# A chunked delta-rule loop turned: gram first, late products between the early copies, values transposed into another PSUM bank, queries loaded apart from keys

## The chip, the cores and the metric

One core of one Trainium2 chip runs the whole program. The metric is the device time of one execution in microseconds; the kernel before has a median of 3756.2 us over three runs (3753.5 to 3761.08).

## What is computed

The reference is one layer of a diffusion backbone: modulated RMSNorm, an input projection, two groups of heads (gated DeltaNet and HGRN2, both scanned forward and backward), an output projection and a squared-ReLU MLP. The change touches the gated DeltaNet scan alone: 8 heads of width 64, two directions, 2304 positions in 36 chunks of 64. Cut to what matters:

```python
kb = k * beta[..., None]
m = einsum('bhnid,bhnjd->bhnij', kb, k) * dec_strict
a = m + eye(CHUNK)
u = triangular_solve(a, v * beta[..., None])
w = triangular_solve(a, kb * exp(gam)[..., None])
qk = einsum('bhnid,bhnjd->bhnij', q, k) * dec_incl
def step(s, xs):
    v_new = u_c - w_c @ s
    o = qd_c @ s + qk_c @ v_new
    s = gl_c * s + kd_c.T @ v_new
    return s, o
```

## The kernel before

The program runs in stages, one after another: norms and modulation, the input projection, the DeltaNet scan (`phase_gdn`), the HGRN2 scan, and the merge, output projection and MLP. Between stages all engines meet at a barrier, so a stage's length adds to the total.

`phase_gdn` computes both directions and all 8 heads of a chunk together: a tile has 128 partitions (two heads of 64) by 2 x 4 x 64 elements. The triangular solve is done by building the inverse of the 64x64 matrix, block by block, in levels. The first level (blocks of 2) is elementwise; five further levels (here 0 to 4) each take these steps:

- `product(l)` on TensorE: two groups of 16 small matmuls (the inverse so far, transposed, and its product with the matrix), into both banks of a PSUM pair; a group is the 16 matmuls that one helper call issues;
- `take(l)` on ScalarE: a copy of both banks to SBUF;
- `grown(l)` on TensorE: one group that multiplies the two copies;
- `grow_block(l)` on VectorE: a predicated copy of the new blocks into the inverse, after which the next level's product may start.

Levels 0 and 1 are computed for chunk n ("early", in PSUM pair `pa`, SBUF tiles `tt`, `nn`, `txs`), while chunk m = n - 1 finishes levels 2 to 4 ("late", in pair `pc`, tiles `tt2`, `nn2`, `txs2`). `product(2)` and `take(2)` still belong to the early side; `late_grown(2)` picks up their result. Copies on ScalarE hand `tt`, `nn` and the masked attention matrix `am` to the late side (`hand_tt`, `hand_nn`, `keep_am`, the last into the one tile `amb`).

The other TensorE steps are `gram` (keys by keys and keys by queries, two groups), `kv` (keys and values transposed, two groups, into both banks of `pd`), `ks` and `qs` (keys and queries by the state), `tz` (inverse by residual), `kdvn` (state update) and `amvn` (attention by new values, into `pb` bank 0). On VectorE `decay` (lines 1470, 1473) makes the first inverse level `tt` and the matrix `nn` from the gram, and `attend` (1479) makes `am`; GpSimd adds a diagonal to `tt` (1424) before `product(0)` may start. `residual`, `keys`, `residual_end`, `carried`, `state` and `output` are the VectorE parts of the recurrence. SyncE loads `grow` (decays), `kqa` (keys and queries for the gram) and `kqvb` (keys, queries, values for the rest).

The order of the work is written out by hand: each engine has a `body` for iteration n, of which `steps` issues number 0 and the last two on their own and the 34 between in a hardware loop. Each step waits on semaphores whose wanted values are worked out from the loop register by `at(...)`. An engine issues in order, so a waiting step holds up all steps behind it. On TensorE the body is, in the loop:

```python
late_grown(2); gram(); late_product(3); ks(); kv(); late_grown(3)
product(0); late_product(4); qs(); grown(0); late_grown(4)
product(1); tz(); grown(1); kdvn(); product(2); amvn()
```

## Time and profile before

| | |
|---|---|
| median of three runs | 3756.2 us (3753.5 to 3761.08) |
| the profiled execution | 3754.0 us, of which the traced span is 3752.1 us |
| TensorE busy over the span | 3278.8 us, 87% |
| VectorE, ScalarE, GpSimd busy | 53%, 44%, 45% |
| mean granted TensorE clock | 0.932 of full speed |
| the DeltaNet scan in the trace | from 1064 to about 1684 us |

In the profile, times are microseconds from the start of the span. PE is TensorE's matmuls, PEld its weight loads, DVE VectorE, ACT ScalarE, POOL GpSimd, SP SyncE; SPq is the issue of DMAs on SyncE's queue. L1470 is line 1470 of the kernel before. Each fp32 matmul shows as two records, so a group of 16 stands as x32. Buffer numbers and trailing digits are left out of names: `g_tt` stands for `tt` and `tt2`, `g_txs` for both copies, `g_o` for `o` and `o1`, `g_s` for `s` and `s1`. Helpers issue the matmuls, so L1105, L1095 and L1085 name a helper and the tiles tell the step.

### The profile page before, as it was taken

Reading aid. Unit: us, or ns where it says so; the run is one execution under the profiler, and the core shown is the slowest. Engines: PE = TensorE matmul, PEld = TensorE weight load, DVE = VectorE, ACT = ScalarE, POOL = GpSimd, SP = SyncE. Lnnn points to the kernel's source line nnn. Section 1 sums busy time; section 2 is a strip of 40 time slices with the busy share of each in tenths; the row PEclk is TensorE's granted clock in tenths of the full one; section 3 lists DMA queues with packets and bytes.
Section 4 is the critical chain, followed back from the end, with each engine's and each line's share of the span. In section 5 each row is a group of like instructions: output and inputs, shape, how many; then the busy total and the mean of one; then the engine's idle time right before and its main releaser. Section 6 shows DMA issues by size and latency. Waiting matters only on the chain. (4 is left out here: it accounts for less than half of the span.)

```text
span 3752.1 us, 114458 instructions
## 1 busy us (share of the span) xinstructions
PE 3278.8 (87%) x49145; PEld 2743.2 (73%) x49145; DVE 1992.7 (53%) x2896; ACT 1644.7 (44%) x2381; POOL 1696.6 (45%) x1364
## 2 busy tenths in 40 slices
PE   6899999999968888875767657999999999999998
PEld 3677888888857777765666526878878887787877
DVE  5488511111015555545666667565565556656575
ACT  5566422433125555542444424564454453323243
POOL 0211222333025555523666246546646656556564
PEclk8899999999979999985787768999999999999999
DMA  5133433353233333325332374766665566645453
GB/s 200 48 67 74 101 90 99 108 146 115 70 93 118 117 117 117 117 81 128 102 104 79 137 250 171 238 227 191 199 230 194 185 230 231 240 169 214 179 224 124
DMA packets 438348, 555.94 MB, mean 148 GB/s; under 512 B 119788, under 2 KB 355664, under 8 KB 413656
## 3 DMA queue, kind: packets, MB, share of 16 engines
q1 hardware_dynamic: 411936, 514.10, 42.8%
q10 hardware_dynamic: 20536, 21.58, 1.7%
q0 software_dynamic: 5632, 16.78, 1.5%
q8 instruction: 180, 2.95, 0.3%
q14 instruction: 64, 0.52, 0.0%
HBM read 354.42 MB, written 197.97 MB: 147 GB/s over the span
## 5 line engine op out<-in xcount | busy, mean ns | idle before, releaser
L3008 PE MATMUL o_pg<-o_t_hi,o_s_hi 128*128 128x512 f32 x2016 | 794.1, 394 | 49.2 <-ACT o_part L3055 14.4
L3010 PE MATMUL o_pg<-o_t_lo,o_s_hi 128*128 128x512 f32 x2016 | 790.1, 392 | 0.0
L3011 PE MATMUL o_pg<-o_t_hi,o_s_lo 128*128 128x512 f32 x2016 | 789.9, 392 | 0.0
L600 PE MATMUL p_pg<-h_hi,p_whi 128*128 128x512 f32 (+1 forms) x1384 | 532.3, 385 | 9.5 <-DVE p_wlo L827 9.5
L600 PE MATMUL p_pg<-h_hi,p_wlo 128*128 128x512 f32 (+1 forms) x1384 | 520.0, 376 | 0.0
L600 PE MATMUL p_pg<-h_lo,p_whi 128*128 128x512 f32 (+1 forms) x1384 | 519.8, 376 | 0.0
L3008 PEld LDWEIGHTS o_pg<-o_t_hi,o_s_hi 128*128 128x128 f32 x2016 | 382.0, 190 | 141.0 <-DVE o_s_lo L3215 37.7
L3011 PEld LDWEIGHTS o_pg<-o_t_hi,o_s_lo 128*128 128x128 f32 x2016 | 381.7, 189 | 80.6
L3010 PEld LDWEIGHTS o_pg<-o_t_lo,o_s_hi 128*128 128x128 f32 x2016 | 382.1, 190 | 78.1
L3215 DVE TENSOR_TENSOR o_s_lo<-o_raw,o_s_hi 128x512 fp32r<-128x512 f32 x288 | 268.0, 933 | 198.7 <-ACT o_s_hi L3044 198.5
L600 PEld LDWEIGHTS p_pg<-h_hi,p_whi 128*128 128x128 f32 x1384 | 262.8, 190 | 61.1 <-DVE p_wlo L827 9.8
L600 PEld LDWEIGHTS p_pg<-h_lo,p_whi 128*128 128x128 f32 x1384 | 262.8, 190 | 51.3 <-issue 5.5
L600 PEld LDWEIGHTS p_pg<-h_hi,p_wlo 128*128 128x128 f32 x1384 | 262.4, 190 | 47.2
L3044 ACT ACTIVATE o_s_hi<-o_raw 128x512 fp32r<-128x512 f32 x288 | 179.9, 625 | 227.2 <-PE o_pg L3011 216.4
L3215 DVE TENSOR_TENSOR o_s_lo<-o_mix,o_s_hi 128x512 fp32r<-128x512 f32 x216 | 213.4, 988 | 123.7 <-ACT o_s_hi L3044 123.6
L2941 POOL TENSOR_TENSOR o_xf<-o_xf,o_part 128x512 f32<-128x512 f32 x90 | 158.3, 1759 | 252.3 <-DVE o_part L3205 206.8
L808 ACT ACTIVATE p_y<-p_pg 128x512 f32<-128x512 f32 (+1 forms) x108 | 96.6, 894 | 379.1 <-PE p_pg L600 293.4
L674 POOL TENSOR_SCALAR p_macc<-p_mw,sc 128x512 f32<-128x512 f32 x8 | 13.7, 1710 | 532.2 <-PE p_pg L620 530.2
L3044 ACT ACTIVATE o_s_hi<-o_mix 128x512 fp32r<-128x512 f32 x216 | 135.4, 627 | 214.0 <-PE o_pg L3011 200.1
L2924 POOL TENSOR_TENSOR o_mix<-o_raw 128x512 f32<-128x512 f32 x72 | 100.4, 1395 | 194.8 <-DVE o_s_lo L3215 135.2
L1925 PE MATMUL b_pf<-b_qp,b_ks 64*64 64x32 f32 x3072 | 145.8, 256 | 48.8 <-ACT b_ax L2040 31.8
L1925 PEld LDWEIGHTS b_pf<-b_qp,b_ks 64*64 64x64 f32 x3072 | 137.8, 179 | 55.8 <-issue 53.5
(331 smaller groups left out, 6516.8 us busy)
## 6 DMA issues: line engine op xcount, KB each, us to landing
o_raw<-in_w_mlp SPq DMA_DIRECT2D x32, 1024.0 KB, 6.4
scr_f<-o_xf SPq DMA_DIRECT2D x64, 512.0 KB, 8.0
o_raw<-scr_f SPq DMA_DIRECT2D x32, 1024.0 KB, 5.4
scr_w<-o_pre SPq DMA_DIRECT2D x16, 1792.0 KB, 7.0
o_t_raw<-scr_w SPq DMA_DIRECT2D x28, 1024.0 KB, 4.7
g_kqvb<-scr_kqv SPq DMA_DIRECT2D x72, 384.0 KB, 3.4
o_xf<-scr_x SPq DMA_DIRECT2D x22, 1024.0 KB, 7.8
p_raw<-in_w_in SPq DMA_DIRECT2D x38, 512.0 KB, 5.8
```

Source lines behind the costliest of these rows:

```text
L600: last = nc.tensor.matmul(pg[0:m, bank, 0:n], w[:, q, k, 0:m], h[bank][:, k, :], start=(k == 0 and j == 0), stop=(k == KT - 1 and j == 2))
L674: nc.gpsimd.tensor_scalar(macc[:, :], w, sc, None, ALU.mult).then_inc(m_part, 1)
L808: last = nc.scalar.activation(put(yrow[u]), src, f)
L1925: nc.tensor.matmul(pf[x, g, h, 0:HD // 2], ks[g][p][lo, h, x], ahead, start=True, stop=True)
L2924: nc.gpsimd.tensor_tensor(mix[:, 0], a21, a22, ALU.add).then_inc(mixed, 1)
L2941: nc.gpsimd.tensor_tensor(t, t, part[:, src], ALU.add).then_inc(x_added, 1)
L3008: nc.tensor.matmul(out, s_hi[:, q, k, :], t_hi[:, q, k, :], start=(not more and k == 0), stop=False, skip_group_check=more)
L3010: nc.tensor.matmul(out, s_hi[:, q, k, :], t_lo[:, q, k, :], start=False, stop=False, skip_group_check=more)
L3011: last = nc.tensor.matmul(out, s_lo[:, q, k, :], t_hi[:, q, k, :], start=False, stop=(k == 3), skip_group_check=more)
L3044: nc.scalar.activation(s_hi[:, q], operand(i, q), ACT.Copy).then_inc(s_hi_ready, 1)
L3215: dve.tensor_tensor(s_lo[:, q], operand(i, q), s_hi[:, q].bitcast(F32), ALU.subtract).then_inc(s_lo_ready, 1)
```

## The change

`gram` and the VectorE steps `decay` and `attend` of chunk n + 1 move to the end of body n, so every early level of a body starts at its top with `product(0)`. `late_product(3)`, `ks` and `late_grown(3)` stand between the early products and copies. `late_grown(2)` becomes `handed_grown` and `late_block(2)` becomes `handed_block`, both at the end of the body of their own chunk. `kv` also moves there, and its values go into `pb` bank 1 instead of `pd` bank 1; `state` and `output` of chunk m wait for it as well. `amvn` now stands before `kdvn`. `keep_am` moves from the top of ScalarE's body n + 1 to the end of body n. On GpSimd the two products that wait for ScalarE's exponentials (`masked`) move behind the state's scaling. The load of keys, queries and values is split: `load_kvb` (keys and values, two runs per partition) waits for `ks`, `load_qb` (queries) for `qs`; the store of the output moves one body later on SyncE.

```diff
@@ sync @@
-                def load_kqvb(i, n):
+                def load_kvb(i, n):
                     for g in range(2):
-                        src = e.skqv[:, ds(chunks(i, n)[g], 1)]
-                        sp.dma_start(kqvb[:, g].rearrange("p (c j) a t -> p c (j a t)", c=1),
-                                     src.rearrange("p c j t -> p c (j t)")).then_inc(kqvb_in, 16)
+                        src = e.skqv[:, ds(chunks(i, n)[g], 1)].rearrange("p c (j a) t -> p (c j) (a t)", a=PAIRS)
+                        sp.dma_start(kvb[:, g].rearrange("p j a t -> p j (a t)"), src[:, 0::2]).then_inc(kvb_in, 16)
+
+                def load_qb(i, n):
+                    for g in range(2):
+                        src = e.skqv[:, ds(chunks(i, n)[g], 1), PAIRS:2 * PAIRS]
...
-                    if i is not None or 0 < n < NCH:
-                        sp.wait_ge(qs_done, at(i, n, 1, 0))
+                    if i is not None or n > 1:
+                        store(i, n - 2)
                     if i is not None or n < NCH:
-                        load_kqvb(i, n)
-                    if i is not None or n:
-                        store(i, n - 1)
+                        if i is not None or n:
+                            sp.wait_ge(ks_done, at(i, n, 1, 0))
+                        load_kvb(i, n)
+                        if i is not None or n:
+                            sp.wait_ge(qs_done, at(i, n, 1, 0))
+                        load_qb(i, n)
@@ tensor @@
                     def kv():
+                        pe.wait_ge(kvb_in, at(i, n, 32, 32))
                         pe.sem_inc(go, 1)
-                        turn(side(pd, 0), chan(kqvb, 0), 1)
-                        turn(side(pd, 1), chan(kqvb, 2)).then_inc(kv_turned, 1)
+                        turn(side(pd, 0), chan(kvb, 0), 1)
+                        turn(side(pb, 1), chan(kvb, 1)).then_inc(kv_turned, 1)
...
                     def amvn():
                         pe.wait_ge(amb_ready, at(i, m, 1, 1))
+                        pe.wait_ge(vn_ready, at(i, m, 1, 1))
...
-                    if c:
-                        late_grown(2)
-                    if a:
-                        gram()
-                    if c:
-                        late_product(3)
-                        ks()
-                        kv()
-                        late_grown(3)
                     if a:
                         product(0)
                     if c:
-                        late_product(4)
-                        qs()
+                        late_product(3)
                     if a:
                         grown(0)
                     if c:
-                        late_grown(4)
+                        ks()
+                        late_grown(3)
                     if a:
                         product(1)
                     if c:
-                        tz()
+                        late_product(4)
                     if a:
                         grown(1)
                     if c:
-                        kdvn()
+                        qs()
+                        late_grown(4)
                     if a:
                         product(2)
                     if c:
+                        tz()
+                    if pre:
+                        gram(i, n + 1)
+                    if c:
                         amvn()
+                        kdvn()
+                    if a:
+                        kv()
+                        handed_grown()
@@ scalar @@
                     def keep_am():
-                        act.wait_ge(am_ready, at(i, m, 1, 1))
-                        if i is not None or m:
-                            act.wait_ge(amvn_done, at(i, m, 1, 0))
+                        act.wait_ge(am_ready, at(i, n, 1, 1))
+                        if c:
+                            act.wait_ge(amvn_done, at(i, n, 1, 0))
...
@@ vector @@
+                def attend(i, n):
+                    dve.wait_ge(ei_ready, at(i, n, 1, 1))
+                    if i is not None or n:
+                        dve.wait_ge(amb_ready, at(i, n, 1, 0))
...
                     def state():
                         dve.wait_ge(kdvn_done, at(i, m, 1, 1))
+                        if a:
+                            dve.wait_ge(kv_turned, at(i, n, 1, 1))
...
                     if c:
-                        late_block(2)
+                        keys()
                     if a:
-                        decay()
-                        attend()
+                        grow_block(0)
                     if c:
                         residual()
                         late_block(3)
-                        keys()
                         residual_end()
                     if a:
-                        grow_block(0)
+                        grow_block(1)
                     if c:
+                        carried()
                         late_block(4)
-                        carried()
+                    if pre:
+                        decay(i, n + 1)
+                        attend(i, n + 1)
                     if a:
-                        grow_block(1)
+                        handed_block()
                     if c:
                         state()
                         output()
```

Two places show how the instructions stand. The first is TensorE at the loop's top. Before, from the top to the first product of the early side (`g_pa<-cst,g_tt` and `g_pa<-g_tt,g_nn` are a `product`, `g_pc<-g_txs` a `late_grown`, `g_kqa` the gram):

```order
L1000 ISA
L1085 MATMUL g_pc<-g_txs 64x64 x16
L1185 ISA
L1085 MATMUL g_pa<-g_kqa 64x64 x32
L1211 REGISTER_ALU
L1212 REGISTER_ALU
L1105 MATMUL g_pc<-cst,g_tt 64x64 x16
L1095 MATMUL g_pc<-g_tt,g_nn 64x64 x16
L1235 REGISTER_ALU
L1085 MATMUL g_pb<-g_s,g_kqvb 64x64 x16
L1105 MATMUL g_pd<-cst,g_kqvb 64x64 x32
```

With the change, from `tz` (`g_pb<-g_z,g_tt`) to the end of the loop, behind whose branch `product(0)` stands:

```order
L1125 MATMUL g_pb<-g_z,g_tt 64x64 x16
L1193 REGISTER_ALU
L1195 REGISTER_ALU
L1095 MATMUL g_pa<-g_kqa 64x64 x32
L1136 MATMUL g_pb<-g_vn,g_amb 64x64 x16
L1147 MATMUL g_pd<-g_vn,g_kd 64x64 x16
L1243 REGISTER_ALU
L1115 MATMUL g_pd<-cst,g_kvb 64x64 x16
L1115 MATMUL g_pb<-cst,g_kvb 64x64 x16
L1095 MATMUL g_pc<-g_txs 64x64 x16
L1000 REGISTER_ALU
L1000 COMPARE_AND_BRANCH
```

Between the gram and the next `product(0)` there stood a late product, `ks`, `kv` and `late_grown(3)`, six groups; there stand now `amvn`, `kdvn`, `kv` and `handed_grown`, five, and `handed_grown` is no longer ahead of the gram.

The second place is ScalarE at the end of the loop. Before, the last copies of the body and, past the branch, `keep_am`:

```order
L1360 ACTIVATE g_vn<-g_pb 128x512
L1353 REGISTER_ALU
L1356 ACTIVATE g_tt<-g_tt 128x512
L1331 REGISTER_ALU
L1332 ACTIVATE g_txs<-g_pa 128x1024
L1000 REGISTER_ALU
L1000 COMPARE_AND_BRANCH
L1342 ACTIVATE g_amb<-g_am 128x2x128
```

With the change `take(2)` stands ahead of the copy of the new values, and the three copies of `keep_am` close the body:

```order
L1346 ACTIVATE g_txs<-g_pa 128x1024
L1373 REGISTER_ALU
L1374 ACTIVATE g_vn<-g_pb 128x512
L1367 REGISTER_ALU
L1370 ACTIVATE g_tt<-g_tt 128x512
L1356 ACTIVATE g_amb<-g_am 128x2x128
L1357 ACTIVATE g_amb<-g_am 64x2x128
L1358 ACTIVATE g_amb<-g_am 64x2x128
L1000 REGISTER_ALU
L1000 COMPARE_AND_BRANCH
```

`keep_am` has moved from behind `take(2)` of one body to behind `hand_tt`, and it waits for the `amvn` of the same body.

## Rows read from the trace of the kernel before

**Rows 1.** Page, part 1: busy time, share of the span, instructions

```profile
PE 3278.8 (87%) x49145; PEld 2743.2 (73%) x49145; DVE 1992.7 (53%) x2896; ACT 1644.7 (44%) x2381; POOL 1696.6 (45%) x1364
```

**Rows 2.** Windows: the scan; one body (stretch, length, busy by engine, clock, DMA)

```profile
1064.00:1684.00 620.00, 493.65 (x27678) 459.40 (x27678) 335.55 (x691) 334.52 (x481) 303.12 (x361) 0.95 0.35 109
1389.24:1404.89 15.65, 13.16 (x784) 12.30 (x778) 9.27 (x19) 9.16 (x14) 8.41 (x10) 1.00 0.37 117
```

**Rows 3.** Line 1470 (`decay`): all instances; timeline, the third and last (start, length)

```profile
L1470 DVE TENSOR_TENSOR g_tt<-g_pa,g_c1e x36: 690/692/693, 1082.6 to 1641.2; 128x512 f32<-128x512 f32 x36
...
1124.02 0.69 DVE L1470 TENSOR_TENSOR g_tt<-g_pa,g_c1e 128x512 f32<-128x512 f32 x1
...
1641.23 0.69 DVE L1470 TENSOR_TENSOR g_tt<-g_pa,g_c1e 128x512 f32<-128x512 f32 x1 [0.25 <-PE g_pa L1085]
```

**Rows 4.** Timeline of PE over one body (start, length; [idle before <- releaser])

```profile
1393.54 0.68 PE L1105 MATMUL g_pa<-cst,g_tt 64*64 64x64 f32 x32
...
1396.36 0.68 PE L1085 MATMUL g_pa<-g_txs 64*64 64x64 f32 x32
...
1397.99 0.69 PE L1105 MATMUL g_pa<-cst,g_tt 64*64 64x64 f32 x32 [0.19 <-DVE g_tt L1484]
...
1402.01 0.69 PE L1105 MATMUL g_pa<-cst,g_tt 64*64 64x64 f32 x32 [0.44 <-DVE g_tt L1484]
...
1402.96 0.68 PE L1126 MATMUL g_pb<-g_vn,g_amb 64*64 64x64 f32 x32
1404.40 0.69 PE L1085 MATMUL g_pc<-g_txs 64*64 64x64 f32 x32 [0.77 <-ACT g_txs L1332]
1404.89 1.14 PE L1085 MATMUL g_pa<-g_kqa 64*64 64x64 f32 x64
1406.25 0.69 PE L1105 MATMUL g_pc<-cst,g_tt 64*64 64x64 f32 x32 [0.23 <-DVE g_tt L1491]
...
1407.29 0.69 PE L1085 MATMUL g_pb<-g_s,g_kqvb 64*64 64x64 f32 x32
1407.78 1.14 PE L1105 MATMUL g_pd<-cst,g_kqvb 64*64 64x64 f32 x64
1408.71 0.69 PE L1085 MATMUL g_pc<-g_txs 64*64 64x64 f32 x32
1409.19 0.69 PE L1105 MATMUL g_pa<-cst,g_tt 64*64 64x64 f32 x32
```

**Rows 5.** Timeline of ACT, same body: `take(0)`, `take(2)`, `keep_am` (first and last copy)

```profile
1394.75 1.02 ACT L1332 ACTIVATE g_txs<-g_pa 128x1024 f32<-128x1024 f32 x1 [0.49 <-PE g_pa L1095]
...
1403.23 1.02 ACT L1332 ACTIVATE g_txs<-g_pa 128x1024 f32<-128x1024 f32 x1 [0.71 <-PE g_pa L1095]
1404.15 0.41 ACT L1342 ACTIVATE g_amb<-g_am 128x256 f32<-128x256 f32 x1
...
1405.00 0.41 ACT L1344 ACTIVATE g_amb<-g_am 64x256 f32<-64x256 f32 x1
```

**Rows 6.** Timeline of DVE, then of POOL: late blocks, `decay`, `attend`, the add

```profile
1393.82 0.74 DVE L1491 COPY_PREDICATED g_tt<-g_msk,g_pc 128x512 f32<-128x512 int32 x1 [0.66 <-issue]
...
1397.10 0.74 DVE L1484 COPY_PREDICATED g_tt<-g_msk,g_pa 128x512 f32<-128x512 int32 x1 [1.37 <-issue]
...
1406.14 0.69 DVE L1470 TENSOR_TENSOR g_tt<-g_pa,g_c1e 128x512 f32<-128x512 f32 x1
...
1407.35 0.68 DVE L1479 TENSOR_TENSOR g_am<-g_pa,g_ei 128x512 f32<-128x512 f32 x1
...
1406.91 1.28 POOL L1424 TENSOR_TENSOR g_tt<-g_tt,g_c 128x512 f32<-128x512 f32 x1 [5.59 <-DVE g_tt L1470]
```

**Rows 7.** Timeline of SP: one pair of `kqvb` loads; landing of all 72

```profile
1396.76 0.87 SPq L1032 DMA_DIRECT2D g_kqvb<-scr_kqv  x2
...
DMA to landing us min/median/max: 3.0/3.4/6.2
```

**Rows 8.** Timeline of PE in the last body: `kv` at half clock

```profile
1667.79 1.99 PE L1105 MATMUL g_pd<-cst,g_kqvb 64*64 64x64 f32 x64
```

More of the change, by code:

```diff
@@ L945, in phase_gdn @@
         glq = sb("g_glq", [P, NCH, 2 * PAIRS])
-        kqa, kqvb = sb("g_kqa", [P, 2, 2, PAIRS, CH]), sb("g_kqvb", [P, 2, 3, PAIRS, CH])
+        kqa, kvb, qb = sb("g_kqa", [P, 2, 2, PAIRS, CH]), sb("g_kvb", [P, 2, 2, PAIRS, CH]), sb("g_qb", [P, *W])
         grow = sb("g_grow", [P, *W])
@@ L1061, in body @@
                         load_kqa(i, n + 1)
-                    if i is not None or 0 < n < NCH:
-                        sp.wait_ge(qs_done, at(i, n, 1, 0))
+                    if i is not None or n > 1:
+                        store(i, n - 2)
                     if i is not None or n < NCH:
-                        load_kqvb(i, n)
-                    if i is not None or n:
-                        store(i, n - 1)
+                        if i is not None or n:
[4 more added lines that the diff above has]
+                        load_qb(i, n)
                 first()
                 body(None, 0)
-                with sp.Fori(0, NCH - 3) as i:
-                    body(i, 1)
+                body(None, 1)
+                with sp.Fori(0, NCH - 4) as i:
+                    body(i, 2)
                 for n in range(NCH - 2, NCH + 1):
                     body(None, n)
+                store(None, NCH - 1)
                 sp.wait_ge(o_out, 32 * NCH + 1)
@@ L1360, in vntake @@
                         nc.scalar.activation(vn[:, :, :, :], pb[:, :, 1], ACT.Copy).then_inc(vn_ready, 1)
+                    if a:
+                        take(0)
                     if c:
-                        keep_am()
                         late_take(3)
@@ L1368, in body @@
                     if a:
-                        take(0)
+                        take(1)
                     if c:
@@ L1373, in body @@
                         hand_nn()
-                        take(1)
+                        take(2)
                     if c:
@@ L1378, in body @@
                         hand_tt()
-                        take(2)
+                        keep_am()
                 steps(act, first, body)
@@ L1395, in seeds, with masked @@
                     nc.gpsimd.tensor_tensor(c1[:, :, :, :], wide(K_L1T), col(cola[:, Q_CN]), ALU.mult).then_inc(c_half, 1)
+                def masked(i, n):
                     pool.wait_ge(c_half, at(i, n, 1, 1))
@@ L1414, in first @@
                     seeds(None, 0)
+                    masked(None, 0)
                     pool.wait_ge(prep_a, 2)
@@ L1431, in body @@
                         nc.gpsimd.tensor_tensor(s1[:, :, :, :], s[:, :, :, :], col(glb[:, :, :]), ALU.mult).then_inc(s1_ready, 1)
+                    if pre:
+                        masked(i, n + 1)
                     if a:
@@ L1441, in _, with decay @@
                 prime(dve, o_ready)
+                def decay(i, n):
+                    dve.wait_ge(exp_ready, at(i, n, 1, 1))
+                    dve.wait_ge(kkq_done, at(i, n, 1, 1))
+                    dve.wait_ge(c1e_ready, at(i, n, 1, 1))
+                    if i is not None or n:
+                        dve.wait_ge(tt2_ready, at(i, n, 1, 0))
+                    dve.tensor_tensor(heads_first(tt), pa[:, :, 0], heads_first(c1e), ALU.mult).then_inc(tt_half, 1)
+                    if i is not None or n:
+                        dve.wait_ge(nn2_ready, at(i, n, 1, 0))
+                    dve.tensor_tensor(heads_first(nn), pa[:, :, 0], heads_first(ee), ALU.mult).then_inc(nn_ready, 1)
+                def attend(i, n):
+                    dve.wait_ge(ei_ready, at(i, n, 1, 1))
+                    if i is not None or n:
+                        dve.wait_ge(amb_ready, at(i, n, 1, 0))
+                    dve.tensor_tensor(heads_first(am), pa[:, :, 1], heads_first(ei), ALU.mult).then_inc(am_ready, 1)
                 def first():
```

71 lines of the change are left out of this document (33 added, 38 removed).

## The prediction

> **What bounds the kernel now.** I read the page's busy times first [rows 1], then the windows that cut the span at the scan's ends, then one body in the timelines of all engines. The page makes TensorE the busiest engine, at 87%, but that is an average over stages. The change touches the scan alone, 620 us long, and there TensorE is busy for 494 us; within one body it is busy for 13.16 of 15.65 us, at full clock [rows 2]. So neither it nor any other engine is full: a chain of waits sets the length of a body. The body is very regular. `decay` runs 36 times, and from its third to its last instance lie 33 bodies in 1641.23 - 1124.02 = 517.2 us [rows 3], 15.67 us each.
>
> The chain is read off TensorE's timeline, starting at `product(0)`, 1393.54 [rows 4]. `product(1)` starts 4.45 later, `product(2)` another 4.02, `late_grown(2)` another 2.39 (it waits for the copy), the gram 0.49, and the next `product(0)` 4.30: 15.65. Two of these pieces are longer than their own data need. In the first round, `grown(0)` starts 2.82 after `product(0)`, though `take(0)` ended at 1395.77, 2.23 after it [rows 5]: a late product and `qs` stood in front. In the last piece the add on GpSimd has finished `tt` at 1406.91 + 1.28 = 1408.19 [rows 6], but TensorE must first issue a late product, `ks`, `kv` and `late_grown(3)`, and comes to `product(0)` at 1409.19.
>
> **Small times used below.** A group starts 0.48 after the one before it, a pair 0.93 to 0.94 (`kv` to `late_grown(3)`), and ends 0.68 after its start [rows 4]. A product ends and its copy starts 1.21 to 1.22 after the product's start; the copy takes 1.02, and TensorE goes on 0.15 after its end (1404.25 to 1404.40) [rows 4, 5]. VectorE starts 0.06 after TensorE's end, its predicated copy takes 0.74, TensorE goes on 0.15 later, and a VectorE step starts about 0.08 before the one ahead of it has ended: 0.61 after the start of a step of 0.69, so I take 0.66 after that of a predicated copy [rows 4, 6]. The three copies of `keep_am` take 1405.41 - 1404.15 = 1.26 [rows 5].
>
> **The new body, from `product(0)` at 0.** *Early levels.* Only `late_product(3)`, over at 1.9, stands before `grown(0)`, which starts at 1.21 + 1.02 + 0.15 = 2.38; its block starts at 3.12 and `product(1)` at 4.01. `ks` and `late_grown(3)` fit in between (they end their issue by 3.9). This saves 0.44 of the first round. In the second round VectorE has `residual` at 3.78 and the late block at 4.39, done at 5.13, so `late_product(4)` starts at 5.28, its copy at 6.50, and `late_grown(4)` at 7.67. That one stands ahead of `product(2)`, which could go at 8.03 and goes at 8.15: 0.12 lost.
>
> *The gram.* It waits for `take(2)`, so it starts at 8.15 + 2.39 = 10.54, no longer behind a grown group (0.49 saved). `decay` can start when it ends, at 11.74, since the late block that stood before it is now behind; the add on GpSimd follows 0.77 later [rows 6] and ends at 13.79, so by the diagonal `product(0)` could start at 13.94. TensorE's own queue behind the gram (`amvn` 11.47, `kdvn` 11.95, `kv` 12.43, `handed_grown` 13.36) is free at 13.84.
>
> *The wait that is added.* `product(0)` also waits for `attend`, and `attend` overwrites `am`, so it waits until `keep_am` of the same body has copied it; `keep_am` overwrites `amb`, so it waits for this body's `amvn`. In the kernel before, these copies ran at the top of the body, far from anyone who waits. Now the chain is: `amvn` at 11.47, ended 12.15, `keep_am` 12.21 to 13.47, `attend` about 13.55 to 14.23 (0.08 is my choice for a hand-over from ScalarE to VectorE, between the 0.06 and 0.15 of the rows), `product(0)` at 14.38. This is later than the diagonal by 0.44 and sets the body: **14.4 us** in place of 15.67. What queues behind the waiting `attend` on VectorE is `handed_block`, `state` and `output`, ending near 16.1; `ks` needs them at 14.38 + 2.87 = 17.2, so they have 1.1 to spare. `state` also waits for `kv`, which ends near 13.6, before `state`'s turn. `masked` on GpSimd is needed by `decay` at 11.7, and nothing there runs later than 7.
>
> *Moves at no cost.* The value transposes write another bank in the same time, and the number of groups is unchanged. SyncE issues one pair of loads more, at most the 0.87 of the old pair [rows 7], hidden in its idle time; if that cover were gone, it would cost 0.87 a body. The loads of keys and values go out after `ks`, near 3.6, and `kv` needs them at 12.43; the second is issued half a microsecond after the first, so a landing of up to 7.9 us is hidden, and the pair before, with more bytes, took 3.4 and at most 6.2 [rows 7].
>
> *The loop's branch.* It now stands directly ahead of `product(0)`. Its price on TensorE is not seen: before, it lay in the 0.96 us between the issue of `amvn` (1402.96 + 0.48) and `late_grown(2)` (1404.40) [rows 4]. There are 14.38 - 13.84 = 0.54 us left to hide it. From below it costs nothing: on ScalarE, `keep_am` started 0.92 after `take(2)`, across the branch and while that copy of 1.02 was ending [rows 5]. From above it costs 0.96 - 0.54 = 0.42 a body. I take nothing, since the ScalarE row is the nearest to it. The Trainium skill (Advanced Engine Details and Errata, Control Flow Timing) gives a compare-and-branch about 108 ns; shown in full it would add 33 x 0.11 = 3.6 us and make the median 3718; no row here shows it on TensorE.
>
> *Ends of the scan.* The three bodies outside the 33 differ. The first two should each gain about 1 us as the others do. At the end, `handed_grown` of the last chunk stands behind `amvn`, `kdvn` and `kv`, where it stood behind nothing: 1.9 us of issue at full clock, and about double where the clock is low, as in the last body, whose `kv` took 1.99 [rows 8] in place of 1.14. Some of it is hidden by `take(2)`, and the last body loses its own `kv`. I take 2.5 lost, so the ends together lose 0.5.
>
> **Sum.** 33 x (15.67 - 14.4) = 41.9 saved, less 0.5: 41.4. Against the profiled execution's 3754.0 us (span 3752.1) this gives 3712.6. The median of the runs is 2.2 higher, so I predict **3715**. No later stage should change its length, as no instruction of it does.
>
> **Rivals.**
> 1. *The branch or its waits show at the loop's top.* At 0.42 a body, 14.8, the gain is 33 x 0.87 = 28.7, less 0.5: 3728. For: the cover shrinks from 0.96 to 0.54. Against: ScalarE hid it wholly.
> 2. *The `amb` wait does not bind* (`amvn` gets through earlier than I think), and the diagonal sets the body: 13.94, gain 33 x 1.73 = 57, time near 3700. Against: gram and `amvn` are in order on TensorE, and no row shortens the gram.
> 3. *The hand-overs of the new chain are longer than the old ones*: `amvn`, `keep_am`, `attend`, `product(0)` cross engines three times in a row, behind steps that each wait for two things. `late_product(3)`, which does so in the kernel before, started 0.23 after its releaser where others show 0.15 [rows 4]. It would take over 1 us a body to leave no gain, a time of 3749 to 3764. Against: each of the rows read is within 0.1 of the others.
> 4. *Slower: the split loads land too late.* They have runs a third as long, there are two more DMAs a body, and they queue on SyncE behind four loads of `grow`, the pair of `kqa` and the store. `kv` then holds `handed_grown`, which holds `product(0)`. It starts to cost at 7.9 + 0.54 = 8.4 us of landing, eats the whole gain at 8.4 + 1.27 = 9.7, and at twice the longest landing seen, 12.4, the body is 18.4 us and the kernel near 3846. Against: 6.2 was the longest of 72 [rows 7], and the DMA engines were busy for 0.37 of the time [rows 2]. The Trainium skill (DMA: Bandwidth & Descriptors, Rules for kernel authors) speaks against such a split: it wants many small transfers coalesced into one large one. By that rule this rival gets its chance; the DMA rows bear it out too little for more.
>
> **How the numbers follow.** Chances: my forecast with its small errors (body 14.15 to 14.65) 0.72; rival 1 or a share of it 0.12; rival 2 0.06; rival 3 0.07, of which half with a gain still over 0.2%; rival 4 0.03. My forecast's own range is 3707 to 3724. The range of 8 in 10 takes in most of rival 1: 3704 to 3729. A measurement of this kernel can tell about 0.2%, 7.5 us, from no change. Faster by more than that: 0.93; within it: 0.04; slower: 0.03.
>
> **What would show it.** Right: `decay` comes every 14.4 us; `attend` starts just after the last copy of `keep_am`, and `product(0)` 0.83 after `attend`; the first round is 4.0 and the second 4.1; VectorE's `decay` and GpSimd's add end some 0.4 before `product(0)`; all at full clock. Wrong: a gap in front of `product(0)` with nothing of `attend` before it (rival 1); `attend` following `decay` without a wait (rival 2); `kv` waiting for a DMA (rival 4); a clock below full in the loop; or stages after the scan of another length.

## The result, and the profile after

The changed kernel takes 3715.3 us (median of 4 executions, 3709.6 to 3717.9); the kernel before, on the same chip, 3754.9 (4 executions, 3749.3 to 3761.1). The ratio is **0.989**, with a 95% interval of 0.987 to 0.991. I had predicted 3715, with a range of 3704 to 3729. The profiled execution took 3716.2 us (span 3714.4, clock 0.934), 37.8 less than the profiled one before; I had predicted 41.4 less. So the level was hit and the gain was 3.6 us short; the level came out right partly because the kernel before had a lower median in this comparison.

A correction first. The part of my document before the prediction says that the values move to "`pb` bank 1", and the prediction that they "write another bank". That misreads the layout. The kernel's PSUM pair is `[P, 2, 2, 4, 64]`, and a *side* (keys or values) is its second dimension of 2, so a piece of each half of the pair and not one half of it. The values move from side 1 of pair `pd` to side 1 of pair `pb`. The kernel makes `state` and `output`, which read the other sides of these two pairs, wait for `kv_turned`; whether they have to is not tested. `product(0)` waits for `attend` because it overwrites both sides of `pa`, and `attend` reads side 1. The sum did not rest on the wrong words, since these waits were in it.

The page's busy times, then the windows view of the scan after the change (its stretch, length, busy time by engine PE, PEld, DVE, ACT, POOL, the granted clock, DMA share and GB/s). They answer to [rows 1, 2].

```profile
PE 3270.2 (88%) x49145; PEld 2739.1 (74%) x49145; DVE 1976.9 (53%) x2896; ACT 1644.0 (44%) x2381; POOL 1698.4 (46%) x1364
```

```profile
1064.00:1644.00 580.00, 491.35 (x27678) 459.65 (x27678) 324.28 (x691) 332.82 (x480) 302.53 (x360) 0.95 0.39 117
```

TensorE's matmuls are as busy as before; there is less time between them. `decay` is again the clock of the scan (timeline of DVE, start and length; the first, third, fourth and last of the 36), as in [rows 3]:

```profile
1079.77 0.69 DVE L1469 TENSOR_TENSOR g_tt<-g_pa,g_c1e 128x512 f32<-128x512 f32 x1 [4.87 <-POOL g_c1e L1415]
...
1121.31 0.69 DVE L1469 TENSOR_TENSOR g_tt<-g_pa,g_c1e 128x512 f32<-128x512 f32 x1 [4.92 <-PE g_pa L1095]
...
1138.64 0.69 DVE L1469 TENSOR_TENSOR g_tt<-g_pa,g_c1e 128x512 f32<-128x512 f32 x1 [2.68 <-PE g_pa L1095]
...
1601.53 0.69 DVE L1469 TENSOR_TENSOR g_tt<-g_pa,g_c1e 128x512 f32<-128x512 f32 x1 [2.73 <-PE g_pa L1095]
```

From the fourth to the last are 32 intervals in 462.89 us: **14.465 us** a body, where [rows 3] give 15.67. The interval from the third to the fourth, which holds the end of the hardware loop's first pass, is 17.33. The change once more, executed beside a later experiment, has the same body within 0.01 us, and 17.53 for that interval. The 33 intervals from the third on take 480.22 us against 517.21 before: 37.0 saved, which is nearly the whole gain. The scan from its first write to the start of the next stage went from 620.95 to 583.72 us (37.2 less); the time ahead of it is 3.1 shorter and the time behind it 2.7 longer, in stages that the change doesn't touch.

One body on TensorE (timeline of PE, after the change), from one `product(0)` to the next, cut to the steps on the path and those ahead of the next `product(0)`; it answers to [rows 4].

```profile
1387.10 0.69 PE L1115 MATMUL g_pa<-cst,g_tt 64*64 64x64 f32 x32 [0.39 <-DVE g_am L1478]
...
1389.49 0.69 PE L1095 MATMUL g_pa<-g_txs 64*64 64x64 f32 x32 [0.18 <-ACT g_txs L1346]
...
1391.13 0.69 PE L1115 MATMUL g_pa<-cst,g_tt 64*64 64x64 f32 x32
...
1395.26 0.67 PE L1115 MATMUL g_pa<-cst,g_tt 64*64 64x64 f32 x32
...
1397.63 1.16 PE L1095 MATMUL g_pa<-g_kqa 64*64 64x64 f32 x64 [0.52 <-ACT g_txs L1346]
1398.58 0.68 PE L1136 MATMUL g_pb<-g_vn,g_amb 64*64 64x64 f32 x32
1399.05 0.67 PE L1147 MATMUL g_pd<-g_vn,g_kd 64*64 64x64 f32 x32
1399.52 0.68 PE L1115 MATMUL g_pd<-cst,g_kvb 64*64 64x64 f32 x32
1399.99 0.68 PE L1115 MATMUL g_pb<-cst,g_kvb 64*64 64x64 f32 x32
1400.46 0.68 PE L1095 MATMUL g_pc<-g_txs 64*64 64x64 f32 x32
```

And the other engines at the end of the same body (timeline, all engines): `decay`, the first and last copy of `keep_am`, GpSimd's add on the diagonal, `attend`, `product(0)`.

```profile
1398.99 0.69 DVE L1469 TENSOR_TENSOR g_tt<-g_pa,g_c1e 128x512 f32<-128x512 f32 x1 [2.72 <-PE g_pa L1095]
...
1399.39 0.42 ACT L1356 ACTIVATE g_amb<-g_am 128x256 f32<-128x256 f32 x1 [0.90 <-PE g_pb L1136]
...
1399.77 1.28 POOL L1442 TENSOR_TENSOR g_tt<-g_tt,g_c 128x512 f32<-128x512 f32 x1 [2.03 <-DVE g_tt L1469]
...
1400.25 0.41 ACT L1358 ACTIVATE g_amb<-g_am 64x256 f32<-64x256 f32 x1
...
1400.76 0.69 DVE L1478 TENSOR_TENSOR g_am<-g_pa,g_ei 128x512 f32<-128x512 f32 x1 [0.48 <-ACT g_amb L1358]
...
1401.56 0.69 PE L1115 MATMUL g_pa<-cst,g_tt 64*64 64x64 f32 x32 [0.42 <-DVE g_am L1478]
```

Read it from the bottom. `product(0)` waited 0.42 for `attend`, `attend` waited 0.48 for the last copy of `keep_am`, and the first copy waited 0.90 for `amvn`. The add on the diagonal had ended at 1401.05, half a microsecond before `product(0)`. The waits view (us in total, times, longest) shows both new waits in nearly every body:

```profile
DVE g_am L1478 <- ACT g_amb L1358: 16.4, 34, 0.5
PE g_pa L1115 <- DVE g_am L1478: 13.9, 33, 0.4
```

### The profile page after: what moved, and what is told of

Same layout as the page of the kernel before. It is cut to its first block and busy times, and to the rows that moved or that the text cites. A ratio compares the mean times of both kernels' runs of the same rounds, so it can differ in the third digit from the quotient of the medians.

```text
span 3714.4 us, 114699 instructions
## 1 busy us (share of the span) xinstructions
PE 3270.2 (88%) x49145; PEld 2739.1 (74%) x49145; DVE 1976.9 (53%) x2896; ACT 1644.0 (44%) x2381; POOL 1698.4 (46%) x1364
## 5 line engine op out<-in xcount | busy, mean ns | idle before, releaser
L1346 ACT ACTIVATE g_txs<-g_pa 128x1024 f32<-128x1024 f32 x108 | 110.6, 1024 | 165.3 <-PE g_pa L1105 165.3
```

Of the source, the lines that this page charges most:

```text
L1346: nc.scalar.activation(txs[:, :, :, :, :], pa[:, :, :, :, :], ACT.Copy).then_inc(tx_ready, 1)
```

## Experiments

My theory (A in what was expected) was that one chain sets the body: early levels, gram, `amvn`, `keep_am`, `attend`, `product(0)`. The rivals were that the diagonal or TensorE's own queue sets it, that the place of the late work or of `kv` is free, and that the split loads matter. Most of the variants below were executed once. I give their time, but I judge by the intervals between the starts of `decay` in the loop ("body" below is their mean), which within one execution lie at most 0.08 us apart, except in the kernel with the doubled loop, while whole executions of one kernel spread over 8 us and more. The kernel before took 3745.5 us beside the first four, 3750.8 (median of 7) beside the next four, and 3748.8 and 3750.8 beside the last two.

### `kdvn` ahead of `amvn`

```diff
                     def kdvn():
+                        pe.wait_ge(vn_ready, at(i, m, 1, 1))
                         pe.wait_ge(o1_ready, at(i, m, 1, 1))
...
                     if c:
-                        amvn()
                         kdvn()
+                        amvn()
```

> kdvn stands before amvn again on TensorE; nothing else differs from the change. Theory A (the body is set by gram, amvn, keep_am, attend, product(0)): amvn starts one group, 0.48 us, later, and everything behind it: a body of 14.46 + 0.48 = 14.94 us, decay to decay, 33 x 0.48 = 16 us more in the scan. Rival B (the body is set by the diagonal: gram, decay, the add on GpSimd): unchanged at 14.46, since the order of amvn and kdvn is not on it. Rival C (TensorE's own queue behind the gram is the bound): unchanged too, since the queue is as long.

Measured: body 14.93 us, total 3730.1. TensorE's queue is as long as before, and yet the body grows by the 0.47 by which `amvn` is later. Timeline of DVE and of PE: `attend`, then `product(0)`.

```profile
1383.32 0.69 DVE L1479 TENSOR_TENSOR g_am<-g_pa,g_ei 128x512 f32<-128x512 f32 x1 [0.95 <-ACT g_amb L1359]
...
1384.11 0.69 PE L1115 MATMUL g_pa<-cst,g_tt 64*64 64x64 f32 x32 [0.89 <-DVE g_am L1479]
```

Both waits are longer by that amount (0.48 to 0.95, 0.42 to 0.89). The added wait on `amb` sets the body, and the swap of `amvn` and `kdvn` in the change is worth 0.47 us a body.

### `keep_am` in one copy

This kernel leaves out the swap of the partition halves in `keep_am`.

```diff
-                        nc.scalar.activation(amb[:, :, 0:2, :], am[:, :, 0:2, :], ACT.Copy)
-                        nc.scalar.activation(amb[halves(1), :, 2:4, :], am[halves(0), :, 2:4, :], ACT.Copy)
-                        nc.scalar.activation(amb[halves(0), :, 2:4, :], am[halves(1), :, 2:4, :], ACT.Copy).then_inc(amb_ready, 1)
+                        nc.scalar.activation(amb[:, :, :, :], am[:, :, :, :], ACT.Copy).then_inc(amb_ready, 1)
```

> keep_am is one copy of the whole tile (about 0.63 us) in place of three (1.26); it leaves out the swap of the two partition halves for half of the heads. Theory A: attend can start 0.63 earlier, but the diagonal then takes over, about 0.4 below: a body of 14.0 to 14.1 us, attend following decay with no wait on ScalarE, product(0) released by GpSimd's add. Rivals B and C: 14.46, unchanged.

Measured: body 14.21, total 3704.0. The direction is right, but the body stops 0.1 to 0.2 above what A gave. Timeline of all engines: the add, `attend`, `handed_grown`, `product(0)`.

```profile
1394.02 1.28 POOL L1440 TENSOR_TENSOR g_tt<-g_tt,g_c 128x512 f32<-128x512 f32 x1 [2.03 <-DVE g_tt L1467]
...
1394.45 0.68 DVE L1476 TENSOR_TENSOR g_am<-g_pa,g_ei 128x512 f32<-128x512 f32 x1
...
1394.70 0.68 PE L1095 MATMUL g_pc<-g_txs 64*64 64x64 f32 x32
...
1395.56 0.69 PE L1115 MATMUL g_pa<-cst,g_tt 64*64 64x64 f32 x32 [0.18 <-issue]
```

`attend` no longer waits. But `product(0)` starts 0.43 after `attend` ended and 0.26 after the add, and the view names no releaser. One group follows another 0.48 apart here, so TensorE was free at 1395.18, 0.38 before. Either a hand-over from GpSimd is slow or the loop's top is. The last two experiments take this up.

### `kv` back in its old place

`kv` stands behind `ks` again and puts the values into the old pair `pd`; `load_kvb` waits for `kv_turned`, `keys` on VectorE stands behind `late_block(3)` again, and `state` and `output` no longer wait for `kv`.

```diff
                         ks()
+                        kv()
                         late_grown(3)
...
-                        kv()
                         handed_grown()
...
-                        turn(side(pb, 1), chan(kvb, 1)).then_inc(kv_turned, 1)
+                        turn(side(pd, 1), chan(kvb, 1)).then_inc(kv_turned, 1)
```

> kv goes back to its old place (body n + 1, between ks and late_grown(3)) and its old PSUM pair (values beside keys in pd); keys() on VectorE stands behind late_block(3) again, the load of keys and values waits for kv, and state and output wait for kv no more. Theory A: behind the gram 0.94 us less is issued, which nothing waits for; between ks and late_grown(3) 0.94 more, where TensorE was free only until about 0.1 before product(1): product(1) starts about 0.7 to 0.9 later, a body of 15.1 to 15.4 us. Rival: the place of kv does not matter, as TensorE has over 1 us of idle time per body: 14.46.

Measured: body 15.17, total 3730.8. Timeline of PE: `product(0)`, `kv`, `product(1)`.

```profile
1384.94 0.75 PE L1115 MATMUL g_pa<-cst,g_tt 64*64 64x64 f32 x32 [1.37 <-DVE g_am L1478]
...
1388.35 1.14 PE L1115 MATMUL g_pd<-cst,g_kvb 64*64 64x64 f32 x64
...
1389.76 0.68 PE L1115 MATMUL g_pa<-cst,g_tt 64*64 64x64 f32 x32
```

`product(1)` comes 4.82 after `product(0)`, in place of 4.03: `kv` takes 0.94, of which 0.15 was free. The second round is 0.08 shorter (4.05 for 4.13). At the end of the body the missing `kv` only lengthens TensorE's wait for `attend` from 0.42 to 1.37. So in its new place `kv` is wholly hidden, and this move, with the change of PSUM pair that allows it, is worth 0.71 us of the 1.2.

### One load in place of two

The changed kernel with keys, queries and values in one load again (384 KB for each direction), issued behind `qs`. `load_kvb` loads all three here, into `kqvb`.

```diff
                         if i is not None or n:
-                            sp.wait_ge(ks_done, at(i, n, 1, 0))
+                            sp.wait_ge(qs_done, at(i, n, 1, 0))
                         load_kvb(i, n)
-                        if i is not None or n:
-                            sp.wait_ge(qs_done, at(i, n, 1, 0))
-                        load_qb(i, n)
```

> One load of keys, queries and values (384 KB per direction, one run of 3 KB per partition) behind qs, as before, with the rest of the change kept. Theory A: it is issued near 8.6 us after product(0), both DMAs by about 8.6 + 0.9, lands 3.4 later at about 12.5 and kv wants it at 12.4: the wait is 0 to 0.3 us, and since TensorE has 0.6 idle before product(0), the body stays 14.46 to 14.6; single bodies with a late landing are longer. Rival (without the split the loads bind): landing plus the queue on SyncE makes kv wait by over 1 us, the body is 15 us or more.

Measured: body 14.47, total 3713.5. The load is issued 7.8 us after `product(0)`, where the split one's first pair goes out at 3.7, and `kv` still starts right behind `kdvn`. The split bought nothing at this length of body, and did no harm either.

### `handed_grown` ahead of the gram

```diff
+                    if a:
+                        handed_grown()
                     if pre:
                         gram(i, n + 1)
...
                         kv()
-                        handed_grown()
```

> The late product that is handed over (32 matmuls, 0.48 us between the starts of its neighbours) stands ahead of the gram again, all else as in the change. Theory A, the chain of one body is early levels, gram, amvn, keep_am, attend, product(0), and all that stands on TensorE ahead of amvn delays it by its full length: gram and amvn start 0.48 us later, the body grows from 14.46 to 14.9 us, the total by 33 to 36 times 0.48, 16 to 17 us, to about 3731. Rival B, the gram's place does not matter since something behind it (the diagonal's add, the loop's top) sets the body: body 14.46, total about 3715. A little under A (14.8) would mean that part of the 0.48 falls in a gap in which the gram waited anyway for the diagonal's copy on ScalarE (0.52 us idle ahead of the gram in the change).

Measured: body 14.93, total 3731.2, with the waits for `keep_am` and `attend` at 0.48 and 0.89. Timeline of PE: the group, the gram, `amvn`.

```profile
1392.36 0.69 PE L1095 MATMUL g_pc<-g_txs 64*64 64x64 f32 x32 [0.52 <-ACT g_txs L1347]
1392.85 1.14 PE L1095 MATMUL g_pa<-g_kqa 64*64 64x64 f32 x64
1393.78 0.68 PE L1136 MATMUL g_pb<-g_vn,g_amb 64*64 64x64 f32 x32
```

Theory A holds: the group takes over the gram's wait of 0.52 and pushes all that follows back by its own 0.48. What the change took from in front of the gram it gained in full. (The prices of `kv`, of the swap and of this group, 0.71, 0.47 and 0.47, add up to more than the 1.21 that the change gained a body, since it also added a wait. Each is what undoing that move alone costs. The later `masked` and the later store were not tested by themselves.)

### `late_product(3)` ahead of `product(0)`

```diff
+                    if c:
+                        late_product(3)
                     if a:
                         product(0)
-                    if c:
-                        late_product(3)
```

> At the top of the body late_product(3) is issued ahead of product(0) instead of behind it; it waits for the block that VectorE makes behind attend. Theory A, the late products are free only because each stands behind the product of the level and runs while the other engines copy: ahead of it, this one delays product(0) by its own wait and its own length, some 1.3 us of wait and 0.5 to 1.0 us of matmuls, so the body becomes 15.8 to 16.4 us and the total 3763 to 3785, slower than the kernel before the change. Rival B, where in the body the late products stand makes no difference, the gain of the change is the gram's place alone: body 14.46, total about 3715.

Measured: body 16.20, total 3776.1: slower than the kernel before. Timeline of PE: the late group, then the early one.

```profile
1390.23 0.69 PE L1115 MATMUL g_pc<-cst,g_tt 64*64 64x64 f32 x32 [1.22 <-DVE g_tt L1517]
...
1391.18 0.68 PE L1115 MATMUL g_pa<-cst,g_tt 64*64 64x64 f32 x32
```

The same two products swapped cost 1.74 us a body. The late group waits 1.22 for a block that VectorE makes behind `attend`, and `product(0)`, which could have gone, waits with it.

### `keep_am` shared with VectorE

VectorE makes the first of the three copies between the two steps of `decay`, ScalarE only the two that swap halves.

```diff
-                        nc.scalar.activation(amb[:, :, 0:2, :], am[:, :, 0:2, :], ACT.Copy)
...
+                def keep_own(i, n):
+                    dve.wait_ge(am_ready, at(i, n, 1, 1))
+                    if i is not None or n:
+                        dve.wait_ge(amvn_done, at(i, n, 1, 0))
+                    dve.tensor_copy(amb[:, :, 0:2, :], am[:, :, 0:2, :]).then_inc(amo_ready, 1)
```

> VectorE makes the first of the three copies of keep_am, behind the first step of decay, and ScalarE only the other two; the same work, shared by two engines. Theory A, the added wait of the change (attend for keep_am) sets the end of the body: ScalarE is done 0.42 us earlier, attend starts 0.3 to 0.4 us earlier, and then the add on GpSimd that ends the diagonal (it ends 0.5 us ahead of product(0) in the change, and TensorE seems to take some 0.26 us behind it) is what product(0) comes after: body 14.2 us as with the single copy, total 8 to 10 us below the change, about 3706. Rival B, the copy on VectorE pushes attend back by as much as ScalarE gains, since VectorE has to wait for amvn too: body 14.46 or a little above, total 3715 to 3722.

> The change itself once more, beside the sharing of keep_am on the same chip. Theory A and every rival: body 14.46 us, 0.989 of the kernel before (within 0.987 to 0.991), about 40 us faster.

Measured over four executions each, on one chip: shared 3701.9 us (3697.1 to 3705.0), the change 3710.7 (3705.0 to 3719.5), the kernel before 3750.8. Ratios to the kernel before: **0.987** (0.985 to 0.988) and **0.989** (0.987 to 0.991). The intervals overlap, so the totals alone hardly part the two; the bodies do, 14.20 against 14.46, as theory A had it. The change came out as expected, 40 us faster than the kernel before; the shared version is 8.8 us below it, with 8 to 10 expected, though its 3701.9 is 4 us under the 3706 that I wrote. It is the fastest version that computes the whole result. Timeline of all engines at the end of a body of the shared version:

```profile
1396.32 0.41 ACT L1357 ACTIVATE g_amb<-g_am 64x256 f32<-64x256 f32 x1 [0.90 <-PE g_pb L1136]
...
1396.53 0.28 DVE L1467 COPY g_amb<-g_am 128x256 f32<-128x256 f32 x1
...
1397.33 0.68 DVE L1487 TENSOR_TENSOR g_am<-g_pa,g_ei 128x512 f32<-128x512 f32 x1
...
1397.39 0.68 PE L1095 MATMUL g_pc<-g_txs 64*64 64x64 f32 x32
...
1398.21 0.69 PE L1115 MATMUL g_pa<-cst,g_tt 64*64 64x64 f32 x32
```

The copy takes 0.28 us on VectorE where it took 0.42 on ScalarE, and it fills time in which `attend` was waiting. `attend` waits for nobody now. `product(0)` starts 0.34 after TensorE was free (1397.39 + 0.48), as with the single copy.

### Two chunks in one pass of TensorE's loop

The shared version, with TensorE's loop holding two bodies, to take every second branch away. The other engines keep their loops.

```diff
-        def steps(eng, first, body):
+        def steps(eng, first, body, unroll=False):
...
+            if unroll:
+                with eng.Fori(0, NCH - 2, 2) as i:
+                    body(i, 1, True, True, True)
+                    body(i, 2, True, True, True)
...
-                steps(pe, first, body)
+                steps(pe, first, body, True)
```

> Built on the kernel with keep_am shared (e7, body 14.19 us). There product(0) starts 0.24 us behind the end of GpSimd's add and 0.34 us after TensorE has issued its last matmul, so either of two things can set it. Only TensorE's loop is changed: one pass holds the bodies of two chunks, so every second body has no branch ahead of product(0). Theory A, the loop's top costs some 0.1 to 0.15 us there: the bodies alternate between 14.19 and about 14.08, in all 16 times 0.11, 2 us, less. Theory B, the 0.24 is the hand-over from GpSimd: all bodies stay at 14.19. Either can be hidden in the total by the first pass of the loop, which now covers two bodies of new code instead of one; if code of double length no longer stays loaded, a gap shows in every body and the loop gets longer than before (rival C).

Measured: 4097.6 us, 1.092 of the kernel before (1.090 to 1.094); the bodies take 23.8 to 29.4 us. It was rival C, at a price I had not imagined. The page's DMA queues (packets, MB, share of 16 engines), first of the change, then of this kernel:

```profile
q8 instruction: 180, 2.95, 0.3%
```

```profile
q8 instruction: 410, 6.72, 0.7%
```

And TensorE in one of its bodies (timeline of PE): groups are cut in the middle, the rest coming up to 2.5 us later (here 1.9), with no releaser but "issue".

```profile
1503.22 0.66 PE L1100 MATMUL g_pb<-g_s,g_kvb 64*64 64x64 f32 x28
1505.74 0.33 PE L1100 MATMUL g_pb<-g_s,g_kvb 64*64 64x64 f32 x4 [1.85 <-issue]
```

The 230 more packets of 16.4 KB are 13.5 in each of 17 passes, some 220 KB, or 110 KB a body if TensorE's code is all of it. In the change, the stretch of 29 bodies from 1160 to 1580 us shows no packet of this queue at all: from this I read that a loop of one body runs from code that is already there, and one of two fetches its code anew in every pass. The Trainium skill (Advanced Engine Details and Errata, ISA Cache) gives TensorE 128 KB for instructions in lines of 16 KB; both the size of the packets and the limit between one body and two agree with that.

The gaps are not the whole price. Ahead of `product(0)` at the end of a pass they reach 4.7 us, and groups behind such a gap run at the lower of TensorE's two clock levels (`product(0)` takes 1.14 us where it takes 0.69 at full clock). From 1160 to 1960 us the granted clock is 0.86, where the shared version has 1.00 in its loop.

The totals can't answer the question about the branch, but one spot of this trace can: the border between the two bodies of a pass, where `product(0)` has its usual two waits and no branch ahead of it. Timeline of all engines: the add, `attend`, `handed_grown`, `product(0)`.

```profile
1548.64 1.27 POOL L1447 TENSOR_TENSOR g_tt<-g_tt,g_c 128x512 f32<-128x512 f32 x1 [4.99 <-DVE g_tt L1480]
...
1549.28 0.68 DVE L1492 TENSOR_TENSOR g_am<-g_pa,g_ei 128x512 f32<-128x512 f32 x1
...
1551.46 0.65 PE L1100 MATMUL g_pc<-g_txs 64*64 64x64 f32 x32
...
1551.93 0.65 PE L1120 MATMUL g_pa<-cst,g_tt 64*64 64x64 f32 x32
```

The step takes 0.47 us, no more than between two groups inside a body. It is 0.46 or 0.47 in all ten passes in which both groups ran at full clock.

### Half of the add, on top of the single copy

The kernel with one copy, in which GpSimd also adds only half of the diagonal's tile; the swap of halves and the other half of the addition are left out.

```diff
-                        nc.gpsimd.tensor_tensor(tt[:, :, :, :], tt[:, :, :, :], c2[:, :, :, :], ALU.add).then_inc(tt_init, 1)
+                        nc.gpsimd.tensor_tensor(tt[:, :, 0:2, :], tt[:, :, 0:2, :], c2[:, :, 0:2, :], ALU.add).then_inc(tt_init, 1)
```

> Built on the kernel with one copy in keep_am (e2: it leaves out the swap of the partition halves), which kept product(0) 0.26 us behind the end of GpSimd's add and 0.38 us behind the moment when TensorE has issued handed_grown. Now GpSimd adds only half of the diagonal's tile as well (the other half of the addition is left out), which takes some 0.64 us in place of 1.28. Theory A, a hand-over from GpSimd takes 0.26: product(0) then comes after attend, 0.11 behind its end, some 0.3 us earlier: body 13.9, total about 3694. Theory B, the loop's top on TensorE takes 0.38 behind the last matmul, whoever else is done: body stays at 14.21 and the total at 3704. Between them (say 14.1) it would be something else at the loop's top that depends on both.

Measured: body 14.21 (total 3709.8). Timeline of all engines: the shorter add, `attend`, `handed_grown`, `product(0)`.

```profile
1397.81 0.73 POOL L1440 TENSOR_TENSOR g_tt<-g_tt,g_c 128x256 f32<-128x256 f32 x1 [2.03 <-DVE g_tt L1467]
...
1398.25 0.68 DVE L1476 TENSOR_TENSOR g_am<-g_pa,g_ei 128x512 f32<-128x512 f32 x1
...
1398.51 0.68 PE L1095 MATMUL g_pc<-g_txs 64*64 64x64 f32 x32
...
1399.36 0.69 PE L1115 MATMUL g_pa<-cst,g_tt 64*64 64x64 f32 x32 [0.18 <-issue]
```

The add is over at 1398.54, `attend` at 1398.93, and `product(0)` starts at 1399.36 all the same. That is 0.85 after the start of `handed_grown`, as with the whole add (0.86) and in the shared version (0.82), where groups inside the body follow at 0.48. Theory B: the loop's top on TensorE costs 0.34 to 0.38 us behind the last matmul. The waits that stand there are not it: the kernel with the doubled loop has the same two waits between the bodies of a pass, both long met, and goes from one group to the next in 0.47. So the cost goes with the end of the pass, the branch and what comes with it; no run takes that apart further.

## Why the prediction was right, and where it was off

The chain was named correctly; the first and fifth experiments each put one group into it and got the group's 0.48 back, and the sixth put a product and its wait into it. Its terms, between starts, as predicted and as measured in the body above:

| step | predicted | measured |
|---|---|---|
| `product(0)` to `product(1)` | 4.01 | 4.03 |
| to `product(2)` | 4.14 | 4.13 |
| to the gram | 2.39 | 2.37 |
| to `amvn` | 0.93 | 0.95 |
| to the first copy of `keep_am` | 0.74 | 0.81 |
| to `attend` | 1.34 | 1.37 |
| to the next `product(0)` | 0.83 | 0.80 |
| body | 14.38 | 14.46 |

- **Early levels and gram**: right within 0.02 each.
- **The added wait**: right in place and size, 0.07 too short ahead of the first copy (ScalarE starts 0.13 behind the end of `amvn`, where I took 0.06). It is what sets the body, as the longer waits of the first experiment show. But my next limit behind it, the diagonal at 13.94, was not the next. The add ends at 13.95 and not at 13.79, since `decay` starts 0.20 behind the end of the gram and not 0.06; and with the chain shortened, TensorE's loop top stopped the body at 14.2.
- **Moves at no cost**: `kv` right (hidden in its new place). The loads right as well: keys and values land in 2.9 us, at most 5.0, against the 7.9 that I found hidden. The rule that I had set against the split, from the Trainium skill (DMA: Bandwidth & Descriptors, Rules for kernel authors), warns above all of transfers under 64 KB. The split loads are of 256 and 128 KB, and nothing of it was to be seen: one load and two give the same body.
- **The loop's branch**: "I take nothing" was right for this kernel, but the row I took it from was the wrong one. ScalarE crosses its loop at no visible cost; on TensorE the top takes 0.34 to 0.38 us. I counted 0.54 left to hide it, and the trace has 0.62 between the end of issue of `handed_grown` (1400.46 + 0.48) and `product(0)`, so it fits, by luck of the cover and not for the reason given. It is what stops the faster version. The 108 ns that the Trainium skill gives for a compare-and-branch (Advanced Engine Details and Errata, Control Flow Timing) would be at most a part of it.
- **The 33 equal bodies** are the step that failed. I counted 33 x 14.4. There are 32 of 14.465 (2.1 us more than at 14.4) and one of 17.33 (2.9 more); together, within rounding, these are the 4.9 us by which the 33 intervals fell short (37.0 for 41.9). Before the change, the loop's first pass was over by the time of the third `decay`, outside the stretch from which I took the mean. Now `decay` stands near the end of the body, and the tail of the first pass, `kv` among it, lies behind the third `decay`. Instruction packets appear there (9 between 1079 and 1139 us, none from 1160 to 1580), and so do gaps without a releaser, the largest in that very `kv`. Timeline of PE, `kv` and the next `product(0)` and `product(1)`, then the window of the interval:

```profile
1124.53 0.64 PE L1115 MATMUL g_pb<-cst,g_kvb 64*64 64x64 f32 x29 [2.01 <-issue]
...
1125.84 1.13 PE L1115 MATMUL g_pa<-cst,g_tt 64*64 64x64 f32 x32
...
1130.86 0.68 PE L1115 MATMUL g_pa<-cst,g_tt 64*64 64x64 f32 x32
```

```profile
1121.31:1138.64 17.33, 14.54 (x781) 13.73 (x777) 9.04 (x19) 9.15 (x13) 8.43 (x10) 0.90 0.33 99
```

  The excess over 14.46 has two parts. From `decay` to `product(0)` it is 4.53 us in place of 2.57, which is the gap. From `product(0)` to `product(1)` it is 5.02 in place of 4.03, because the groups behind the gap run at the lower clock level: 1.13 us a group in place of 0.69, and a granted clock of 0.90 for the interval, where I had asked for full clock throughout. Nor is the size fixed. The same interval is 0.8 to 2.1 us longer than the body in the five variants that held full clock there, and 2.9 to 3.9 in the change, its repetition and three variants, whose clock was 0.90 or 0.91.

- **Ends of the scan**: 0.5 lost was the guess for what lies outside the 33, a gain of 2.0 in the first two bodies and 2.5 lost in the tail. The first two intervals gained nothing (41.54 against 41.40 us). They are some 6 us longer than a body of the loop for different reasons. The first ran wholly at the lower clock level (0.50 of full), before the change as after it, and holds little but the early levels. The second ran at full clock (0.99) but has five gaps without a releaser, 5.4 us in all, at steps that run there for the first time. That these are why the better order gained nothing there is argued, not tested. The tail, from the last `decay` to the next stage, gained 0.65 (43.12 against 43.77). From the last `product(0)` to the last output it lost 1.1, but `decay` now stands 1.8 us closer ahead of that `product(0)`, which my sum, counted from `decay`, left out. The two errors nearly cancel, and by luck: what lies in the scan outside the 33 gained 0.2 where I had 0.5 lost.

The total's agreement is thus better than its parts: the sum against the profiled execution was 3.6 us too hopeful (4.9 in the 33, less 0.7 at the ends and 0.5 outside the scan), and the median of the kernel before was 1.3 lower in the comparison than in the runs shown ahead.

## What to carry to other kernels

Follow the chain to the step that releases the next round, and on an in-order queue put steps of the other chain, above all those that wait, behind its steps and not ahead of them: the same two products swapped cost 1.74 us a body here. When a step moves to where it guards a buffer, ask who else can do a part of it: a third of `keep_am`, given to an engine that was waiting for it anyway, took the body from 14.46 to 14.20. Before unrolling a loop, count the code of its longest engine, and when extrapolating one body, check which instance is the loop's first pass, before and after, and the granted clock of that stretch.

## What the hardware showed that I had not expected

- A TensorE loop of two bodies instead of one, some 220 KB of code a pass, refetches it every time: 14.2 us a body became 26.5 (mean of 33 intervals), the kernel 9% slower than the one before, with gaps of up to 2.5 us inside its groups and up to 4.7 at the end of a pass that no semaphore explains, and a granted clock of 0.86 in place of 1.00.
- Where code of the loop ran for the first time, TensorE stood still without a releaser: 5.4 us in five gaps in the second interval, and 2.0 in one gap behind the third `decay`, with 1.0 more at the lower clock level behind it.
- From the last group of a pass to the first of the next, TensorE takes 0.82 to 0.86 us, against 0.48 between neighbours inside and 0.47 between two bodies of one pass. ScalarE showed no such gap [rows 5].
- A copy of 128x256 fp32 from SBUF to SBUF took 0.28 us on VectorE and 0.42 on ScalarE.
